# A two-layer encoder on one core: keys of the sample set as one group, sliding attention with 128-row operands, and the experts' small gather taken four at a time

## The chip, the core and the metric

The kernel runs on one core of a Trainium2 chip and takes no part of its work to the host. The metric is the device time of one execution in microseconds. Of the kernel before, three runs were timed: median 4251.25 us, lowest 4249.6 us, highest 4270.22 us.

The core has a matrix engine (TensorE; PE in the profile), a vector engine (VectorE, DVE), a scalar engine (ScalarE, ACT), a general engine (GpSimd, POOL) and an engine that here only issues transfers (SyncE, SP). They run side by side, each in its own order, and wait for each other by semaphores. Each engine's DMA instructions stand in that engine's order too.

## The reference, cut to what matters

Two token sets share the weights: a prompt of 1024 tokens and a sample of 256. Attention is within a set; expert capacity is counted by set.

```python
def diff_attention(q, k, v, lam):           # 4 heads, q and k 2 x 64, v 128
    s = einsum('bqhcd,bkhcd->bhcqk', qblk, k) * scale
    p = softmax(s)
    a = p[:, :, 0] - lam * p[:, :, 1]
    return einsum('bhqk,bkhe->bqhe', a, v)

def sliding_window_attention(q, k, v, sink): # 8 query heads, 2 kv heads of 64, |i-j| <= 128
    # a block of 128 queries against 3 blocks of keys, masked
    m = maximum(max(s), sink); e = exp(s - m)
    pr = e / (sum(e) + exp(sink - m))
    return einsum('bnhgqk,bnkhd->bnqhgd', pr, vb)

def ec_moe(h, w_router, w_gate, w_up, w_down):   # 16 experts
    aff = softmax(h @ w_router); vals, idx = top_k(aff.T, cap)   # cap 128 prompt, 32 sample
    xe = h[idx]
    ye = (silu(xe @ w_gate) * (xe @ w_up)) @ w_down * vals
    return zeros.at[idx].add(ye)

# per layer (DEPTH = 2)
x = x + concat(diff_attention, sliding_window_attention) @ w_out
x = x + ec_moe(rms_norm(x))
x = x + sigmoid(rms_norm(x) @ w_ple_gate) * (p[i] @ w_ple_proj)
```

## The kernel before

A loop over the two layers holds seven stages in a row, each a block that all engines leave together: the input projection, the dense (differential) attention `stage_attend`, the sliding attention `stage_window`, the output projection with the router `stage_mix`, the choice of tokens `stage_choose`, the experts `stage_experts` and the gated embedding `stage_embed`. The order on each engine is written out by hand; no planner reorders it. TensorE gets exact enough products out of its fast 32-bit format by splitting a number into a high part (ScalarE copies it in that format) and a low part (VectorE subtracts).

**Dense attention.** A step is one block of 128 queries of one head: 8 steps of the sample (4 heads, 2 blocks) and then 32 of the prompt. A group is one head's keys in one set, so there are 8 groups. At the first step of a group SyncE loads the keys of the next one (`load_k`, L458) into the single buffer `k_raw`, after a wait for the split of the last ones; ScalarE splits off the high part (`split_k`, L492), VectorE the low one (L548). A group of the sample lasts two steps. Queries come in chunks of up to four blocks (`load_q`, L466). In a step TensorE forms scores (L610, L611) for both halves c = 0 and 1, VectorE takes the maximum (L560), ScalarE the exponential (L508), VectorE combines both halves (L589), TensorE transposes (L620) and multiplies by v (L633).

**Sliding attention.** A unit is one block of 128 queries with one kv head, four query heads at a time; 20 units. All operands (keys, values, sink, masks, queries) are loaded at the stage's start by SyncE (L724 to L738). Keys and queries of 64 components lie on 64 of the 128 partitions, so TensorE's score passes use 64 rows of the array: high query by high keys (L867), high query by low keys (L868), two 128-column mask products of 128 rows (L870), low query by high keys (L872). Behind the scores of a unit stand the value products of the unit two before (L883, 12 of them), then the transposes of the unit one before (L891, 12). Blocks 2 to 7 of the prompt are in a loop, the rest is written out. The weights `w_out` are split in this stage too, in four pieces near its end.

**Experts.** Each expert takes 12 pieces of weights of 1 MB through a ring of four, 160 tokens (128 of the prompt, 32 of the sample) per piece, L1436. GpSimd gathers the 128 rows (L1297) and the 32 rows (L1298) of the next expert's tokens, with an indirect DMA each. TensorE turns them into columns behind the pieces 8 and 9: for each of eight column blocks one transpose of 128 by 128 (`xp`, L1401) and one of 32 by 128 (`xs`, L1402). ScalarE copies the result to `xt` in four parts (L1328).

Of the kernel before, what the change touches and what calls it, by code (L numbers as in the profile page):

```python
# [16 lines left out]
P = 128  # L17
D = 1024
# [367 lines left out]
def stage_attend(nc, sem, layer, io):  # L386


    SETS = ((PROMPT, SAMPLE), (0, PROMPT))
    QT = 4  # L390
    steps, groups, chunks = [], [], []
    for off, S in SETS:
        for h in range(DA_HEADS):
            groups.append((off, S, h, len(steps)))
            for t in range(S // P):
                if t % QT == 0:
                    chunks.append((off, h, t, min(QT, S // P), len(steps)))
                steps.append((off, S, h, t, len(groups) - 1, len(chunks) - 1))
    N = len(steps)
    with ExitStack() as ctx:  # L400
# [25 lines left out]
        at_done, valued, stored = (sem_(n) for n in ("at_done", "valued", "stored"))  # L426
        lam_loaded, lam_dots, lam_exps, lam_chain = (sem_(n) for n in ("lam_loaded", "lam_dots", "lam_exps", "lam_chain"))

        def last_of(g):

            return groups[g + 1][3] if g + 1 < len(groups) else N

        def done_with(j):

            return chunks[j + 1][4] if j + 1 < len(chunks) else N

        def k_turn(n, lag):

            off, S, h, t, g, j = steps[n]
            first = groups[g][3]  # L440
            at_c = {2 + lag: (0,), 3 + lag: (1,)} if S == PROMPT else {lag: (0, 1)}
            return [(g + 1, c) for c in at_c.get(n - first, ())] if g + 1 < len(groups) else []

        def q_turn(n, lag):

            j = steps[n][5]
            when = lag + 1 if chunks[j][3] == QT else lag
            return j + 1 if n - chunks[j][4] == when and j + 1 < len(chunks) else None

        with nc.Block() as block:  # L450
            @block.sync
            def _(sp):
                def load_k(g):
                    off, S, h, _ = groups[g]
                    if g:
                        sp.wait_ge(k_lo_done, 2 * g)
                    for half in range(2):
                        sp.dma_start(k_raw[half * HD:(half + 1) * HD, :, 0:S],  # L458
                                     io["qkT"][h + 4, :, off:off + S].rearrange("(c d) s -> d c s", c=2)).then_inc(k_loaded, 16)

                def load_q(j):
                    off, h, t0, nt, _ = chunks[j]
                    if j >= 2:
                        sp.wait_ge(q_lo_done, j - 1)
                    for half in range(2):
                        sp.dma_start(q_raw[half * HD:(half + 1) * HD, j % 2, :, 0:nt * P],  # L466
                                     io["qkT"][h, :, off + t0 * P:off + (t0 + nt) * P].rearrange("(c d) s -> d c s", c=2)).then_inc(q_loaded[j % 2], 16)
# [8 lines left out]
                for n in range(N):  # L476
                    off, S, h, t, g, j = steps[n]
                    if chunks[j][4] == n and j + 2 < len(chunks):
                        load_q(j + 2)
                    if groups[g][3] == n and g and g + 1 < len(groups):  # L480
                        load_k(g + 1)
                    if n == 1:
                        sp.dma_start(v_p[:], io["v"][0:PROMPT, 0:DA_HEADS * P].rearrange("(k p) d -> p k d", p=P)).then_inc(v_loaded[0], 16)

            @block.scalar
            def _(act):
                def split_k(g, c):
                    S = groups[g][1]
                    act.wait_ge(k_loaded, 32 * (g + 1))
                    if g >= 2:  # L490
                        act.wait_ge(scored[1], last_of(g - 2))
                    act.activation(k_hi[:, g % 2, c, 0:S], k_raw[:, c, 0:S], ACT.Copy).then_inc(k_hi_done, 1)  # L492

                def split_q(j):
                    w = chunks[j][3] * P
# [1195 lines left out]
```

## Time and profile before

| | us |
|---|---|
| timed runs: median (lowest, highest) | 4251.25 (4249.6, 4270.22) |
| profiled execution | 4236.22 |
| its span, first to last instruction | 4234.5 |
| TensorE busy | 3829.2 (90%) |
| VectorE busy | 1417.4 (33%) |
| ScalarE busy | 1111.2 (26%) |
| GpSimd busy | 181.2 (4%) |
| mean granted TensorE clock | 0.921 of full |

Times in the profile are microseconds from the first instruction. "Busy" counts an engine's own instructions; a line in square brackets at the end of a row of the timeline is the idle time of that engine just before it, and what ended it. The granted clock has two levels, 1.2 GHz (0.50) and 2.4 GHz (1.00); a figure between is a mean over a stretch. A matrix product of full 32-bit numbers counts as two records. The stages of the first layer lie about here: projection 0 to 337, dense attention 341 to 557, sliding attention 557 to 804, output projection and choice of tokens to 1037, experts to 1986, embedding to 2120.

### The profile page before, as it was taken

Reading aid. Unit: us, or ns where it says so; the run is one execution under the profiler, and the core shown is the slowest. Engines: PE = TensorE matmul, PEld = TensorE weight load, DVE = VectorE, ACT = ScalarE, POOL = GpSimd, SP = SyncE. Lnnn points to the kernel's source line nnn. Section 1 sums busy time; section 2 is a strip of 40 time slices with the busy share of each in tenths; the row PEclk is TensorE's granted clock in tenths of the full one; section 3 lists DMA queues with packets and bytes.
Section 4 is the critical chain, followed back from the end, with each engine's and each line's share of the span. In section 5 each row is a group of like instructions: output and inputs, shape, how many; then the busy total and the mean of one; then the engine's idle time right before and its main releaser. Section 6 shows DMA issues by size and latency. Waiting matters only on the chain. (4 is left out here: it accounts for less than half of the span.)

```text
span 4234.5 us, 61256 instructions
## 1 busy us (share of the span) xinstructions
PE 3829.2 (90%) x23524; PEld 3426.0 (81%) x23524; DVE 1417.4 (33%) x2528; ACT 1111.2 (26%) x2110; POOL 181.2 (4%) x274
## 2 busy tenths in 40 slices
PE   5995989896999999997969959898969999999978
PEld 4884868783999999997758848687849999999967
DVE  4555943445100000001355559434351001000013
ACT  3224844322100000001432248443221000000013
POOL 0000000000011110110000000000000011110000
PEclk9997967797999999998989979777979999999989
DMA  5213110132887777784342131102238788777743
GB/s 178 64 61 97 41 49 12 57 111 85 271 246 242 241 233 240 245 250 152 114 139 65 59 97 41 51 13 74 103 107 265 244 245 247 242 236 236 244 141 109
DMA packets 541503, 629.72 MB, mean 149 GB/s; under 512 B 26096, under 2 KB 496240, under 8 KB 541296
## 3 DMA queue, kind: packets, MB, share of 16 engines
q1 hardware_dynamic: 529088, 586.09, 43.7%
q0 software_dynamic: 12288, 41.95, 4.4%
q8 instruction: 78, 1.28, 0.1%
q14 instruction: 49, 0.40, 0.0%
HBM read 551.96 MB, written 81.26 MB: 150 GB/s over the span
## 5 line engine op out<-in xcount | busy, mean ns | idle before, releaser
L1436 PE MATMUL e_ps_w<-e_xt,e_w 128*128 128x160 f32 x8192 | 1127.8, 300 | 1.2 <-ACT e_xt L1328 1.2
L1436 PEld LDWEIGHTS e_ps_w<-e_xt,e_w 128*128 128x128 f32 x8192 | 1119.2, 191 | 2.2 <-issue 1.4
L1436 PE MATMUL e_ps_w<-e_hid,e_w 128*128 128x160 f32 x4096 | 580.2, 300 | 0.0
L1436 PEld LDWEIGHTS e_ps_w<-e_hid,e_w 128*128 128x128 f32 x4096 | 560.8, 190 | 2.0
L1380 DVE TENSOR_TENSOR e_hid<-e_ps_w,e_gate 128x320 f32<-128x320 f32 x128 | 62.9, 491 | 932.3 <-PE e_ps_w L1436 932.3
L87 PE MATMUL p_ps_mm<-p_w_hi,p_ht_hi 128*128 128x512 f32 (+1 forms) x800 | 308.5, 386 | 32.6 <-DVE p_w_lo L287 19.7
L1367 DVE TENSOR_SCALAR e_yp<-e_ps_y,vals 128x256 f32<-128x256 f32 x128 | 61.8, 483 | 735.9 <-PE e_ps_y L1412 735.9
L89 PE MATMUL p_ps_mm<-p_w_hi,p_ht_lo 128*128 128x512 f32 (+1 forms) x800 | 300.0, 375 | 0.0
L88 PE MATMUL p_ps_mm<-p_w_lo,p_ht_hi 128*128 128x512 f32 (+1 forms) x800 | 299.3, 374 | 0.0
L1344 ACT ACTIVATE e_gate<-e_ps_w 128x320 f32<-128x320 f32 x128 | 55.9, 437 | 926.9 <-PE e_ps_w L1436 926.9
L1351 ACT ACTIVATE e_yt<-e_ps_w 128x320 f32<-128x320 f32 x128 | 55.9, 437 | 661.9 <-PE e_ps_w L1436 661.9
L610 PE MATMUL d_ps_s<-d_k_hi,d_q_two 128*128 128x512 f32 (+1 forms) x288 | 131.0, 455 | 94.5 <-ACT d_e L508 58.3
L87 PEld LDWEIGHTS p_ps_mm<-p_w_hi,p_ht_hi 128*128 128x128 f32 x800 | 154.1, 193 | 60.8 <-DVE p_w_lo L287 21.5
L883 PE MATMUL w_ps_o<-w_v,w_at 128*128 (+1 forms) x960 | 175.5, 365 | 6.2 <-ACT w_at L782 6.2
L883 PEld LDWEIGHTS w_ps_o<-w_v,w_at 128*128 128x128 f32 x960 | 168.6, 275 | 15.3 <-issue 7.7
L508 ACT ACTIVATE d_e<-d_ps_s,d_neg_max 128x1024 f32<-128x1024 f32 (+1 forms) x160 | 157.6, 985 | 71.6 <-DVE d_neg_max L560 70.6
L560 DVE TENSOR_REDUCE d_neg_max<-d_ps_s 128x1 f32<-128x1024 f32 (+1 forms) x160 | 167.6, 1060 | 25.2 <-PE d_ps_s L611 24.4
L89 PEld LDWEIGHTS p_ps_mm<-p_w_hi,p_ht_lo 128*128 128x128 f32 x800 | 153.6, 192 | 27.6
L88 PEld LDWEIGHTS p_ps_mm<-p_w_lo,p_ht_hi 128*128 128x128 f32 x800 | 154.5, 193 | 24.5
L610 PEld LDWEIGHTS d_ps_s<-d_k_hi,d_q_two 128*128 128x128 f32 x288 | 59.0, 205 | 113.3 <-issue 66.3
L633 PE MATMUL d_ps_o<-d_v_p,d_at 128*128 128x128 f32 x1024 | 133.7, 275 | 0.0
L633 PEld LDWEIGHTS d_ps_o<-d_v_p,d_at 128*128 128x128 f32 x1024 | 128.1, 191 | 5.0
(190 smaller groups left out, 5245.0 us busy)
## 6 DMA issues: line engine op xcount, KB each, us to landing
e_w<-in_w_gate_e SPq DMA_DIRECT2D x128, 1024.0 KB, 5.2
e_w<-in_w_up_e SPq DMA_DIRECT2D x128, 1024.0 KB, 5.7
e_w<-in_w_down_e SPq DMA_DIRECT2D x128, 1024.0 KB, 5.3
p_w_raw<-in_w_in SPq DMA_DIRECT2D x18, 1024.0 KB, 5.4
qkT<-p_qk_st SPq DMA_DIRECT2D x60, 256.0 KB, 2.3
p_x<-y SPq DMA_DIRECT2D x20, 512.0 KB, 3.7
m_x<-y SPq DMA_DIRECT2D x20, 512.0 KB, 4.1
y<-m_x SPq DMA_DIRECT2D x20, 512.0 KB, 2.6
```

The lines of the kernel that those rows point to most:

```text
L87: pe.matmul(out, a[0], b[0], start=first, stop=False)
L88: pe.matmul(out, a[0], b[1], start=False, stop=False)
L89: return pe.matmul(out, a[1], b[0], start=False, stop=last)
L508: act.activation(e[:, n % 2, c, 0:S], ps_s[:, c, 0:S], ACT.Exp, bias=neg_max[:, n % 2, c:c + 1], accum_out=sums[:, n % 4, c:c + 1]).then_i ...
L560: dve.tensor_reduce(neg_max[:, n % 2, c:c + 1], ps_s[:, c, 0:steps[n][1]], AX_X, ALU.max, negate=True).then_inc(max_done[c], 1)
L610: pe.matmul(ps_s[:, c, c0:c0 + cw], q, k_hi[:, g % 2, c, c0:c0 + cw], start=True, stop=False)
L633: mm = pe.matmul(ps_o[:, n % 2, 0:P], at[:, n % 2, k, :], v[:, k, h * P:(h + 1) * P], start=k == 0, stop=k == kb - 1)
L883: mm = pe.matmul(ps_o[:, g, :], at[:, k, g, :], v[:, bass.ds(fb + k, 1), n * HD:(n + 1) * HD].squeeze(1), start=k == 0, stop=k == 2)
L1344: act.activation(gate[:], out, ACT.Silu).then_inc(silu_done, 1)
L1367: dve.tensor_scalar(yp[:, c], ps_y[:, q % 2, 0:CH], io["vals"][:, 0, bass.ds(e, 1)], None, ALU.mult)
L1380: dve.tensor_tensor(hid[:, 2 * q:2 * q + 2, :], ps_w[:, (2 * q + 1) % 4, 0:B2 * SLOTS].rearrange("p (k t) -> p k t", k=B2), gate[:], ALU.m ...
L1436: mm = pe.matmul(ps_w[:, s % 4, m * SLOTS:(m + 1) * SLOTS], w[:, s % RING, k, m * P:(m + 1) * P], (xt if s < 8 else hid)[:, k, :], start=k ...
```

## The change

There are three parts.

1. In the dense attention the four heads' keys of the sample stand side by side in the 1024 columns of one group; its queries come as two chunks of two heads. There are 5 groups instead of 8. Each half c is a transfer of its own, so a load of keys or queries is four transfers instead of two. A scores instruction reads its head's 256 columns at an offset.
2. The operands of the sliding attention have tensors outside the two stages and are loaded by SyncE within the dense stage (11 transfers at step 16 in its order). Keys and queries are loaded twice, on partitions 0 to 63 and 64 to 127; `q_two` holds the high part of the queries on the lower and the low part on the upper half. Two score passes of 128 rows (by high keys and by low keys) take the place of three of 64. The loop is written out; score, maximum and exponential go by halves of a unit (two query heads), and so do the value products; `at` has two buffers; `w_out` is split in eight pieces over units 2 to 17. The semaphores of the two stages are cleared separately, so there is one more clearing between them.
3. In the experts stage the sample's tokens of four experts are gathered by one indirect DMA of 128 rows, turned by eight full transposes per four experts and kept in `xst`; VectorE copies an expert's 32 columns from there to `xt` (`place`). The four rounds are all done by the end of expert 0's piece 5. The choice of tokens writes the list `rows_s4` for it with four more small VectorE instructions and one more for a split copy.

```diff
 def stage_attend(nc, sem, layer, io):
+    steps = [(PROMPT, SAMPLE, h, t, 0, h // 2, h * SAMPLE, (h % 2) * SAMPLE + t * P) for h in range(DA_HEADS) for t in range(ST)]
+    steps += [(0, PROMPT, h, t, 1 + h, 2 + 2 * h + t // QT, 0, (t % QT) * P) for h in range(DA_HEADS) for t in range(PT)]
...
                 def load_k(g):
                     if g:
                         sp.wait_ge(k_lo_done, 2 * g)
                     for half in range(2):
-                        sp.dma_start(k_raw[half * HD:(half + 1) * HD, :, 0:S],
-                                     io["qkT"][h + 4, :, off:off + S].rearrange("(c d) s -> d c s", c=2)).then_inc(k_loaded, 16)
+                        for c in range(2):
+                            to = k_raw[half * HD:(half + 1) * HD, c, :]
+                            if g:
+                                sp.dma_start(to, io["qkT"][g + 3, c * HD:(c + 1) * HD, 0:PROMPT]).then_inc(k_loaded, 16)
+                            else:
+                                sp.dma_start(to.rearrange("d (h s) -> d h s", h=DA_HEADS),
+                                             io["qkT"][4:8, c * HD:(c + 1) * HD, PROMPT:ROWS].rearrange("h d s -> d h s")).then_inc(k_loaded, 16)
...
+                    if n == 16:
+                        for half in range(2):
+                            rows = slice(half * HD, (half + 1) * HD)
+                            sp.dma_start(io["w_k_raw"][rows].rearrange("d h b t -> d h (b t)"), io["qkT"][12].rearrange("(h d) t -> d h t", d=HD)).then_inc(next_loaded, 16)
+                            for u in range(2):
+                                sp.dma_start(io["w_q_raw"][rows, u], io["qkT"][8 + 2 * u:10 + 2 * u, :, 0:P].rearrange("c (g d) t -> d (c g) t", d=HD)).then_inc(next_loaded, 16)
+                        for lo, nb, r0 in ((1, 8, 0), (10, 2, PROMPT)):
+                            sp.dma_start(io["w_v"][:, lo:lo + nb, :], io["v"][r0:r0 + nb * P, 512:640].rearrange("(b p) d -> p b d", p=P)).then_inc(next_loaded, 16)
...
 def stage_window(nc, sem, layer, io):
-                            pe.matmul(out, q_hi[:, n, g, :], kh, start=True, stop=False)
-                            pe.matmul(out, q_hi[:, n, g, :], kl, start=False, stop=False)
-                            for side, c0 in ((0, 0), (1, 2 * P)):
...
-                            mm = pe.matmul(out, q_lo[:, n, g, :], kh, start=False, stop=True)
...
+                    for g in (2 * c, 2 * c + 1):
+                        pe.matmul(ps_s[:, g, 0:W3], q_two[:, b, g, :], kh, start=True, stop=False)
+                        for side in range(2):
+                            pe.matmul(ps_s[:, g, 2 * side * P:(2 * side + 1) * P], identb[:], masks[:, side, t, :], start=False, stop=False, skip_group_check=True)
+                        mm = pe.matmul(ps_s[:, g, 0:W3], q_two[:, b, g, :], kl, start=False, stop=True)
...
+                for u in range(N + 2):
+                    if u < N:
+                        scores(u, 0)
+                    if u >= 2:
+                        value(u - 2, 0)
+                    if 1 <= u <= N:
+                        turn(u - 1)
+                    if u < N:
+                        scores(u, 1)
+                    if u >= 2:
+                        value(u - 2, 1)
...
 def stage_experts(nc, sem, layer, io):
-                    nc.gpsimd.indirect_dma_start(xs[:], None, io["h"], bass.IndirectOffsetOnAxis(ap=is_g[0:CAP_S, 0:1], axis=0)).then_inc(gathered, 16)
+                def gather_four(r):
+                    if r >= 2:
+                        pool.wait_ge(x_turned, 2 * r)
+                    nc.gpsimd.indirect_dma_start(xs[:, r % 2, :], None, io["h"], bass.IndirectOffsetOnAxis(ap=io["rows_s4"][:, r:r + 1], axis=0)).then_inc(io["gathered_s"][r % 2], 16)
...
+                def place(e, need):
+                    if need:
+                        dve.wait_ge(xt_done, need)
+                    dve.tensor_copy(xt[:, :, P:SLOTS], xst[:, :, bass.ds(e, 1), :].squeeze(2)).then_inc(xs_placed, 1)
...
-                    for k in range(B2):
-                        c = slice((2 * g + k) * P, (2 * g + k + 1) * P)
-                        pe.transpose(ps_x[:, g % 2, k * SLOTS:k * SLOTS + P], xp[:, c], io["ident"][:])
-                        mm = pe.transpose(ps_x[:, g % 2, k * SLOTS + P:(k + 1) * SLOTS], xs[:, c], io["ident"][0:CAP_S, 0:CAP_S])
+                    for k in range(4):
+                        c = slice((4 * g + k) * P, (4 * g + k + 1) * P)
+                        mm = pe.transpose(ps_x[:, g, k * P:(k + 1) * P], xp[:, c], io["ident"][:])
```

SyncE at the start of the dense stage; `d_lam_v` are the four lambda vectors, `d_v_s` the sample's values. Before:

```order
L466 DMA d_q_raw<-qkT 64x2x256 x2
L458 DMA d_k_raw<-qkT 64x2x256 x2
L472 ISA
L472 DMA d_lam_v<-in_lambda_q 128x64
L472 DMA d_lam_v<-in_lambda_k 128x64
L472 DMA d_lam_v<-in_lambda_q 128x64
L472 DMA d_lam_v<-in_lambda_k 128x64
L466 DMA d_q_raw<-qkT 64x2x256 x2
L458 DMA d_k_raw<-qkT 64x2x256 x2
```

After:

```order
L463 DMA d_q_raw<-qkT 64x2x256 x4
L450 DMA d_k_raw<-qkT 64x4x256 x4
L469 ISA
L469 DMA d_lam_v<-in_lambda_q 128x64
L469 DMA d_lam_v<-in_lambda_k 128x64
L469 DMA d_lam_v<-in_lambda_q 128x64
L469 DMA d_lam_v<-in_lambda_k 128x64
L463 DMA d_q_raw<-qkT 64x2x256 x4
L448 DMA d_k_raw<-qkT 64x1024 x4
```

The second load of keys, which was the sample's second head, is the prompt's first head in the changed kernel, and stands at the same place.

TensorE in the middle of the sliding attention: the last of four query heads' scores, then values and transposes. Before:

```order
L867 MATMUL w_ps_s<-w_k_hi,w_q_hi 128x384
L868 MATMUL w_ps_s<-w_k_lo,w_q_hi 128x384
L870 MATMUL w_ps_s<-w_masks,w_identb 128x128 x2
L872 MATMUL w_ps_s<-w_k_hi,w_q_lo 128x384
L883 MATMUL w_ps_o<-w_v,w_at 128x64 x12
L891 MATMUL w_ps_t<-ident,w_e 128x128 x12
```

After (the last query head of the first half, then what follows):

```order
L847 MATMUL w_ps_s<-w_k_hi,w_q_two 128x384
L849 MATMUL w_ps_s<-w_masks,w_identb 128x128 x2
L850 MATMUL w_ps_s<-w_k_lo,w_q_two 128x384
L862 MATMUL w_ps_o<-w_v,w_at 128x64 x6
L873 MATMUL w_ps_t<-ident,w_e 128x128 x12
L847 MATMUL w_ps_s<-w_k_hi,w_q_two 128x384
```

One 384-column pass per query head is gone. Of the twelve value products, six stayed ahead of the transposes and six moved behind the second half of the scores, and the transposes moved in between the two halves.

TensorE in the experts stage, where the next expert's tokens are turned, between two pieces of the down weights. Before:

```order
L1436 MATMUL e_ps_w<-e_hid,e_w 128x160 x16
L1401 MATMUL e_ps_x<-ident,e_xp 128x128
L1402 MATMUL e_ps_x<-ident,e_xs 128x32
L1401 MATMUL e_ps_x<-ident,e_xp 128x128
L1402 MATMUL e_ps_x<-ident,e_xs 128x32
L1401 MATMUL e_ps_x<-ident,e_xp 128x128
L1402 MATMUL e_ps_x<-ident,e_xs 128x32
L1401 MATMUL e_ps_x<-ident,e_xp 128x128
L1402 MATMUL e_ps_x<-ident,e_xs 128x32
L1411 MATMUL e_ps_y<-ident,e_yt 128x128
```

After (behind piece 8, and behind piece 9):

```order
L1478 MATMUL e_ps_w<-e_hid,e_w 128x160 x16
L1427 ISA
L1432 MATMUL e_ps_x<-ident,e_xp 128x128 x4
L1478 MATMUL e_ps_w<-e_hid,e_w 128x160 x16
L1432 MATMUL e_ps_x<-ident,e_xp 128x128 x4
L1451 MATMUL e_ps_y<-ident,e_yt 128x128
```

The four 32-row transposes (with 32 columns of identity) between the large ones are no longer there; those of four experts stand together as `e_xs 128x128 x8`, four times in all, ahead of and within expert 0.

## Rows read from the trace of the kernel before

**Rows 1.** Page, part 2: granted TensorE clock in 40 slices.

```profile
PEclk9997967797999999998989979777979999999989
```

**Rows 2.** Stretches: start:end, length, busy (count) by engine, PEclk, DMA share, GB/s.

```profile
347.18:393.63 46.45, 16.84 (x64) 14.16 (x64) 20.59 (x55) 18.78 (x56) 0.00 (x0) 0.54 0.54 139
393.63:556.70 163.07, 154.99 (x1040) 137.98 (x1040) 143.45 (x177) 127.03 (x211) 0.00 (x0) 0.98 0.17 39
556.70:570.41 13.71, 0.00 (x0) 0.03 (x1) 1.98 (x3) 2.21 (x3) 1.24 (x6) 0.63 0.87 165
570.41:804.36 233.95, 228.28 (x1120) 182.55 (x1120) 87.43 (x204) 98.43 (x223) 0.00 (x0) 0.68 0.09 28
1053.47:1985.89 932.42, 918.26 (x6640) 894.61 (x6640) 95.79 (x196) 90.84 (x193) 85.70 (x122) 0.99 0.78 239
2461.26:2508.66 47.40, 17.02 (x64) 14.34 (x64) 20.59 (x55) 18.67 (x56) 0.00 (x0) 0.54 0.53 135
2671.06:2684.98 13.92, 0.00 (x0) 0.03 (x1) 1.98 (x3) 2.20 (x3) 1.25 (x6) 0.57 0.86 163
2684.98:2904.56 219.58, 213.91 (x1120) 172.13 (x1120) 87.43 (x204) 98.21 (x223) 0.00 (x0) 0.73 0.09 30
```

**Rows 3.** Timeline (start us, us), dense stage, sample set: SyncE's issues.

```profile
341.25 1.37 SPq L466 DMA_DIRECT2D d_q_raw<-qkT  x2
...
377.81 1.26 SPq L458 DMA_DIRECT2D d_k_raw<-qkT  x2
```

**Rows 4.** Timeline, same stretch, ScalarE: the K splits that waited.

```profile
363.91 0.72 ACT L492 ACTIVATE d_k_hi<-d_k_raw 128x256 fp32r<-128x256 f32 x2 [4.35 <-DMA d_k_raw<-qkT]
...
373.05 0.72 ACT L492 ACTIVATE d_k_hi<-d_k_raw 128x256 fp32r<-128x256 f32 x2 [2.35 <-DMA d_k_raw<-qkT]
...
386.19 2.00 ACT L492 ACTIVATE d_k_hi<-d_k_raw 128x1024 fp32r<-128x1024 f32 x2 [6.38 <-DMA d_k_raw<-qkT]
```

**Rows 5.** Timeline, window stage, TensorE: a unit at full clock.

```profile
657.14 0.34 PE L867 MATMUL w_ps_s<-w_k_hi,w_q_hi 64*128 x1
657.32 0.33 PE L868 MATMUL w_ps_s<-w_k_lo,w_q_hi 64*128 x1
657.58 0.29 PE L870 MATMUL w_ps_s<-w_masks,w_identb 128*128 x2
657.79 0.44 PE L872 MATMUL w_ps_s<-w_k_hi,w_q_lo 64*128 x1
658.08 0.33 PE L867 MATMUL w_ps_s<-w_k_hi,w_q_hi 64*128 x1
...
660.04 2.89 PE L883 MATMUL w_ps_o<-w_v,w_at 128*128 x24
662.76 1.48 PE L891 MATMUL w_ps_t<-ident,w_e 128*128 128x128 f32 x12
...
668.11 2.89 PE L883 MATMUL w_ps_o<-w_v,w_at 128*128 x24
```

**Rows 6.** Stretches of the window stage: scores, values, transposes, scores, values.

```profile
603.06:609.68 6.62, 6.62 (x21) 3.77 (x20) 1.53 (x5) 3.19 (x6) 0.00 (x0) 0.50 0.00 0
609.68:614.86 5.18, 5.18 (x26) 5.18 (x25) 1.87 (x4) 1.33 (x5) 0.00 (x0) 0.50 0.09 27
614.86:617.55 2.69, 2.69 (x13) 2.36 (x13) 0.42 (x1) 0.00 (x0) 0.00 (x0) 0.50 0.00 0
618.30:621.60 3.30, 3.30 (x19) 2.04 (x18) 1.47 (x5) 1.37 (x3) 0.00 (x0) 1.00 0.02 5
621.87:627.04 5.17, 5.17 (x25) 5.17 (x25) 1.90 (x4) 2.24 (x9) 0.00 (x0) 0.50 0.08 25
```

**Rows 7.** Timeline, experts stage, TensorE: half of one turn of tokens.

```profile
1210.01 0.27 PE L1401 MATMUL e_ps_x<-ident,e_xp 128*128 128x128 f32 x1
...
1211.69 4.61 PE L1436 MATMUL e_ps_w<-e_hid,e_w 128*128 128x160 f32 x32
```

**Rows 8.** Timeline, TensorE: the first transpose of the experts stage.

```profile
1047.61 0.48 PE L1401 MATMUL e_ps_x<-ident,e_xp 128*128 128x128 f32 x1 [10.91 <-DMA e_xs<-h,e_is_g]
```

More of the change, by code:

```diff
@@ L657, in stage_window @@
     N = TILES * SW_KV
+    units = [(t, n) for t in range(TILES) for n in range(SW_KV)]
+    KEYS = ((1, 5, 0), (5, 9, 4 * P), (10, 12, PROMPT))
     with ExitStack() as ctx:
@@ L698, in first_block, with parts_for @@
         def first_block(t):
-            return t if not isinstance(t, int) or t < 8 else t + 1
-        def steps(eng, step):
-            for t in range(2):
-                for n in range(2):
-                    step(t, n, 2 * t + n, lambda k, u=2 * t + n: u - k >= 0)
-            with eng.Fori(2, 8) as t:
-                for n in range(2):
-                    step(t, n, t * 2 + n, lambda k: True)
-            for u in range(16, N + 3):
-                step(u // 2, u % 2, u, lambda k, u=u: u - k < N)
+            return t if t < 8 else t + 1
+        def parts_for(t):
+            return 1 if t < 3 else 2 if t < 8 else 3
         with nc.Block() as block:
@@ L741, in step @@
+                for u in range(N):
+                    if u >= 2:
+                        load_q(u)
+                    if u % 2 == 1 and u // 2 < KD:
+                        m = u // 2
                         if m >= 2:
                             sp.wait_ge(w_lo_done, m - 1)
-                        sp.dma_start(w_raw[:, m % 2], io["w_out"][bass.ds(layer, 1), m * WK * P:(m + 1) * WK * P, :].squeeze(0).rearrange("(k p) n -> p k n", p=P)).then_inc(w_loaded[m % 2], 16)
-                steps(sp, step)
+                        sp.dma_start(w_raw[:, m % 2, :], io["w_out"][bass.ds(layer, 1), m * P:(m + 1) * P, :].squeeze(0)).then_inc(w_loaded[m % 2], 16)
@@ new lines, in value @@
+                def value(u, half):
+                    t, n = units[u]
+                    fb = first_block(t)
+                    if half == 0:
+                        pe.wait_ge(at_done, u + 1)
+                        if u >= 1:
+                            pe.wait_ge(stored, u)
+                    for g in (2 * half, 2 * half + 1):
+                        for k in range(3):
+                            mm = pe.matmul(ps_o[:, g, :], at[:, u % 2, k, g, :], v[:, fb + k, n * HD:(n + 1) * HD], start=k == 0, stop=k == 2)
+                    if half:
+                        mm.then_inc(valued, 1)
@@ L1254, in source, with chunk @@
             return io[name][bass.ds(layer * E + e, 1), :, q * CH:(q + 1) * CH].squeeze(0).rearrange("(k p) f -> p k f", p=P)
+        def chunk(e, g):
+            return g if isinstance(e, int) and e == 0 else e * 2 + 8 + g
         def experts(eng, body):
@@ L1382, in body @@
                             split(q - 1)
+                    if more:
+                        place(e + 1, 10 if first else 0)
                     for q in range(3):
@@ L1619, in encoder @@
         io.update(own)
[L1620 removed]
+        io["gathered_s"] = [ctx.enter_context(nc.semaphore(f"gathered_s{b}")) for b in range(2)]
+        io.update(ident=ident, logits=logits, vals=vals, rows=rows, rows_s4=rows_s4, eps=small[:, 4:5], lam_init=small[:, 0:2], lam_rest=small[:, 2:4])
         with nc.Block() as block:
```

426 lines of the change are left out of this document (217 added, 209 removed).

## The prediction

> **What bounds the kernel now.** I read the stretches by stage first, then the timeline of the engine that a stage waits for, and the granted clock last, as it is what the busy figures do not show.
>
> Three different limits meet the three parts. In the sample's steps of the dense stage TensorE works 16.84 of 46.45 us and VectorE 20.59 [rows 2]: nobody is the bound, the eight steps are a chain that waits. The longest waits are ScalarE's for the keys of the next head: 4.35, 2.35 and 6.38 us, 13.1 together [rows 4]. The last of them is a load issued at 377.81 whose split starts at 386.19, 8.4 us later [rows 3, 4].
>
> In the sliding stage TensorE is busy 228.28 of 233.95 us (213.91 of 219.58 in layer 1), while ScalarE has 98.43 and VectorE 87.43 [rows 2]. With 20 units that is 4.9 and 4.4 us a unit for them, and 11.7 for TensorE. But a unit takes TensorE 8.07 us where the clock is full (values to values, 660.04 to 668.11 [rows 5]) and 14.5 where it is at half (603.06 to 617.55 [rows 6]). The stage's mean clock is 0.68 and 0.73, against 0.98 and 0.99 in the dense and experts stages [rows 2]; in the page it shows as the sevens and sixes between nines [rows 1]. In front of the stage stand 13.7 us (13.9) in which TensorE has nothing, since all operands are loaded there, at 165 GB/s [rows 2].
>
> In the experts stage TensorE is busy 918.26 of 932.42 us at clock 0.99, and the DMA engines 0.78 at 239 GB/s [rows 2]: TensorE is the bound, transfers are near. What it does beside the weights' products counts in full.
>
> **Dense stage, sample (about -10.5 us, -11.5 in layer 1).** Gone are the three waits, 13.1 us, and three turns of keys, each a split of two by 0.36 us on ScalarE [rows 4] and about as long on VectorE, 1.5 us a turn, 4.5 in all. Against that, the first score comes later: keys of four heads are four transfers instead of two behind four of queries instead of two. SyncE needs 1.37 us for two [rows 3], so 2.7 us for four more, and the split is of 1024 columns (1.0 us, two are 2.00 [rows 4]) instead of 256, 0.65 more on ScalarE and as much on VectorE: 4 us. The four lambda vectors stand behind the same four transfers, so they do not add. What is late next is the load of the prompt's first keys. It waits until both low splits are done, and takes some 8.4 us as above; ScalarE wants it two steps later, 2 by 2.3 us, so 3.5 us are waited. -13.1 - 4.5 + 4 + 3.5 = -10.1. If every wait were hidden it would be -17, and if the new load came as late as the three old ones together, -2. I take -10.5 and 1 us more in layer 1, whose stretch is 0.95 us longer [rows 2].
>
> The 11 new transfers at step 16 lie in SyncE's order behind the load of the third head's keys and ahead of the queries of step 20, whose loads are issued a chunk early. They take SyncE some 6 us, by 0.63 each [rows 3]; the dense stage moves 39 GB/s at share 0.17 [rows 2], and its steps take over 4 us each. I cost them at nothing; uncovered they would be 20 us a layer (3 MB at the 165 GB/s of the loads before the sliding stage). GpSimd's nine memsets (six before, 1.24 us) lie beside the first splits.
>
> **In front of the sliding stage (-9.6 and -9.8 us).** With the operands there, the gap is the one more clearing of semaphores (I put 0.4), a split of queries (half of VectorE's and ScalarE's 2 us there), one of keys on both engines and the hand-overs: ScalarE 0.6 and 1.06, VectorE 1.22 behind it, 4.1 us in all, instead of 13.7 and 13.9 [rows 2].
>
> **Sliding stage (-72 and -58 us).** A query head's scores are four pieces: 0.18 us from the first pass to the second, 0.26 to the masks, 0.21 for them, 0.29 for the third pass, 0.94 in all (657.14 to 658.08 [rows 5]). The first pass goes, since the one before the masks keeps its 0.26: 0.76. Four heads save 0.72 us a unit; values (2.72) and transposes (1.42) stay as they are [rows 5], and more changes between kinds cost perhaps 0.05. That is 7.4 us a unit at full clock. The other engines' 4.9 and 4.4 us stay below it, and w_out's splits, 15 us of ScalarE's 98, are now spread. Per half of a unit the way from the last score through maximum and exponential to the transposes has the values and the next scores before it, 2.9 us, which covers it by about one.
>
> Then the clock. TensorE is without a gap here and still at half for long. The 3.3 us at full begin right behind transposes, which fill all rows (614.86 to 617.55, then 618.30 to 621.60 at 1.00), and behind those scores it is 0.50 again [rows 6]. The scores are the one kind of work in the kernel that uses 64 of 128 rows. The dense stage, with the same kinds of work at full height, holds 0.98 for 163 us, and the experts 0.99 for 932 [rows 2]. So I take it that full-height scores no longer let it fall, and that it is at full from the first transposes on. The gap of 4.1 us before the stage will still drop it, as the 13.7 us do. By the Trainium skill ("TensorE: Matmul & The Clock Gate", Part 1: The HAM clock gate) the clock is released by how busy TensorE is; by that rule the height would not matter, which is the first rival below. The trace does not agree with it here: 5.17 of 5.17 us busy at 0.50 [rows 6].
>
> 20 units by 7.4 are 148 us. Add 7 for the first 1.2 units at half (13.1 us each: 14.5 less four passes of 0.32), 4 for the filling of the chain and 3 for waits at its end: 162. Against 233.95 and 219.58 [rows 2] that is -72 and -57.6.
>
> **Choice and experts (-34 us a layer).** Before expert 0: five more small VectorE instructions, +0.6. The first transpose waited 10.91 us for the small gather, the second of the two [rows 8]; now the large one alone releases TensorE, but two rounds of 128 rows are queued behind it, and the copy by ScalarE and `place` come on top: -4 to +5, I take -1. A turn of tokens was two by 1.68 us (1210.01 to 1211.69 [rows 7]); eight transposes of 128 by 128 now take 0.94, by the 0.118 of the twelve in 1.42 us [rows 5]: -2.42 by 15 turns, -36.3. Rounds 1 to 3 add 3 by 0.94, +2.8. `place` runs behind expert e's last gate-and-up product, four pieces of 4.4 us ahead of its use; cover gone it would cost 0.5 us an expert. GpSimd issues one DMA less per expert. Sum -33.9 a layer.
>
> **Sum.** 22 + 19.4 + 129.6 + 67.8 = 238.8 us. From the profiled execution, 4236.2 us (1.7 more than its span), this leaves 3997. The median shown, 4251.25, is 0.35% above that execution; so 4011 for a median, and I say 4010.
>
> **Rivals.**
> *The clock stays as it is in the sliding stage* (TensorE was fully busy, so its rows were not the reason). For it: half clock also covers stretches of values, at 128 rows [rows 6]. Against: full clock everywhere else. Units then shrink from 11.7 and 11.0 us by 7.4 in 8.07, to 214.5 and 201.4 us: -37.6 instead of -129.6, 92 us less gain, 4102.
> *The experts are held by the transfers.* Their 12 MB per expert now have 55 instead of 57.4 us, so some 250 GB/s with the gathers. For it: 0.78 and 239 already [rows 2]. Against: TensorE waits hardly ever. The 68 us would not come: 4078.
> *Slower.* The same transfers, but with weights coming so late that TensorE idles long enough for the clock to fall, as it does before the sliding stage. Place: pieces 0 to 3 behind each turn. Price: each us of products at half clock takes one more us. It decides from 240 us on, 7.5 us per expert of 55, that is when a seventh of the stage is at half; at a fifth it would be 4300. Against: 932 us at 0.99 [rows 2], with loads started three pieces ahead.
> *The change doesn't do what it says* in one part: the loads at step 16 delay the dense stage by their 20 us a layer and eat the gain in front of the next: 4050.
>
> **How the numbers follow.** Forecast 0.70 (3975 to 4045: dense part within -2 and -17 a layer, the units 7.3 to 7.7 us, the start of the experts within 9 us), clock as before 0.14, transfers 0.06, loads at step 16 0.05, slower 0.03, other 0.02. To hold 8 in 10 the range goes from 3968 up to 4080, which leaves out the clock's case. A measurement tells 0.5%, about 21 us, from no change: faster 0.96, same 0.01, slower 0.03.
>
> **What would show it.** Right: the sliding stage at a clock of 0.93 or more and about 162 us long, in front of it 4 us; first score to first prompt score 36 us, with one wait of 2 to 5 us for keys; experts at 55.0 us each and clock 0.99. Wrong: clock 0.7 in the sliding stage, or waits of TensorE for exponentials there; waits of TensorE for `e_w`; a wait for `d_q_raw` about step 20.

## The result, and the profile after

The changed kernel takes 3934.35 us (median of four runs, 3932.72 to 3935.45) against 4258.02 us of the kernel before: a ratio of 0.9238, 95% interval 0.921 to 0.9265. The direction was forecast, the size was not: 4010 us was said, with 3968 as the low end. The profiled execution's span fell from 4234.5 to 3931.1 us, by 303 us where the sum had 239.

By stretches, first layer and second, in us (each from the start or end of one of TensorE's instructions to that of another; those of before as in [rows 2] where they stand there. [rows 2] ends the dense stage 0.4 us and the sliding stage 0.5 us behind TensorE's last instruction, at 556.29 and 803.90, so these two rows moved by that much less and the gap by 0.4 us more):

| stretch | before | after | moved by | forecast |
|---|---|---|---|---|
| projection's end to first dense score | 10.5, 10.4 | 17.8, 17.3 | +7.4, +7.0 | +4 |
| first score to first prompt score | 46.45, 47.40 | 22.48, 22.58 | -24.0, -24.8 | -14.5, -15.5 |
| rest of the dense stage | 163.1, 162.4 | 161.1, 162.2 | -2.0, -0.2 | 0 |
| gap before the sliding stage | 13.71, 13.92 | 3.95, 3.96 | -9.8, -10.0 | -9.6, -9.8 |
| sliding stage | 233.95, 219.58 | 144.03, 144.62 | -89.9, -75.0 | -72, -57.6 |
| sliding stage's end to the last turn of the lists | 232.4, 235.5 | 232.6, 233.5 | +0.3, -2.0 | 0 |
| from there to the first expert product | 17.2, 17.3 | 15.8, 16.4 | -1.4, -0.9 | -0.4 |
| experts, first product to last transpose | 918.4, 918.0 | 880.6, 881.0 | -37.7, -36.9 | -33.5 |

Of the 64 us that the span fell by beyond the sum, 35 are in the two sliding stages, 12 in the sample's steps with their start, 8 in the experts; the rest is spread.

The page of the profile after, part 2, the granted clock in 40 slices:

```profile
PEclk9998999998999999998979989899889999999989
```

The sevens and sixes of [rows 1] are gone. The stretches of the changed kernel, with the columns of [rows 2]: sample steps, gap, sliding stage, experts of the first layer, then the first three of the second:

```profile
352.52:375.00 22.48, 14.71 (x65) 11.45 (x65) 17.95 (x46) 15.38 (x46) 0.00 (x0) 0.70 0.78 216
536.10:540.05 3.95, 0.00 (x0) 0.03 (x1) 1.98 (x3) 2.47 (x4) 2.00 (x9) 0.99 0.33 124
540.05:684.08 144.03, 131.22 (x1040) 117.47 (x1040) 86.41 (x209) 98.23 (x228) 0.00 (x0) 0.94 0.21 60
932.56:1812.00 879.44, 879.44 (x6538) 877.92 (x6539) 97.10 (x207) 83.60 (x168) 67.28 (x92) 1.00 0.80 252
2307.77:2330.35 22.58, 14.90 (x64) 11.88 (x65) 18.08 (x47) 15.48 (x46) 0.00 (x0) 0.65 0.79 218
2492.53:2496.49 3.96, 0.01 (x1) 0.03 (x1) 1.98 (x3) 2.46 (x4) 2.01 (x9) 0.92 0.37 128
2496.49:2641.11 144.62, 132.91 (x1040) 118.56 (x1040) 86.35 (x209) 98.33 (x228) 0.00 (x0) 0.92 0.20 59
```

Two things are to be seen. The clock in the sliding stage went from 0.68 and 0.73 to 0.94 and 0.92, as forecast. And TensorE is busy 131 of 144 us there: it works less than my 7.4 us a unit, and now it waits. The timeline of TensorE in the changed kernel (start, length; in brackets the idle time before and who ended it) shows two units:

```profile
656.38 0.42 PE L847 MATMUL w_ps_s<-w_k_hi,w_q_two 128*128 128x384 f32 x1
656.64 0.29 PE L849 MATMUL w_ps_s<-w_masks,w_identb 128*128 128x128 bf16 x2
656.73 0.42 PE L850 MATMUL w_ps_s<-w_k_lo,w_q_two 128*128 128x384 f32 x1
656.99 0.33 PE L847 MATMUL w_ps_s<-w_k_hi,w_q_two 128*128 128x384 f32 x1
...
657.52 1.45 PE L862 MATMUL w_ps_o<-w_v,w_at 128*128 128x64 f32 x12
658.80 1.48 PE L873 MATMUL w_ps_t<-ident,w_e 128*128 128x128 f32 x12
660.04 0.42 PE L847 MATMUL w_ps_s<-w_k_hi,w_q_two 128*128 128x384 f32 x1
...
664.34 1.52 PE L862 MATMUL w_ps_o<-w_v,w_at 128*128 128x64 f32 x12 [0.61 <-DVE mix L813]
...
673.00 0.42 PE L847 MATMUL w_ps_s<-w_k_hi,w_q_two 128*128 128x384 f32 x1
```

Two heads' scores take 1.14 us (656.38 to 657.52), 0.57 a head, where 0.94 stood before [rows 5] and 0.76 was forecast. Six values take 1.28, twelve transposes 1.24. Two units take 12.96 us (660.04 to 673.00) with one wait of 0.61, so 6.2 a unit without it.

### The profile page after: what moved, and what is told of

Same layout as the page of the kernel before. It is cut to its first block and busy times, and to the rows that moved or that the text cites. A ratio compares the mean times of both kernels' runs of the same rounds, so it can differ in the third digit from the quotient of the medians.

```text
span 3931.1 us, 59898 instructions
## 1 busy us (share of the span) xinstructions
PE 3561.2 (91%) x23172; PEld 3265.4 (83%) x23172; DVE 1421.0 (36%) x2564; ACT 1098.0 (28%) x2056; POOL 156.4 (4%) x224
## 5 line engine op out<-in xcount | busy, mean ns | idle before, releaser
L862 PEld LDWEIGHTS w_ps_o<-w_v,w_at 128*128 128x128 f32 x960 | 120.5, 197 | 16.2 <-issue 14.8
L862 PE MATMUL w_ps_o<-w_v,w_at 128*128 128x64 f32 x960 | 120.6, 277 | 12.1 <-DVE mix L813 12.1
L87 PE MATMUL m_ps_o<-w_out_hi,m_mt_hi 128*128 128x512 f32 x320 | 127.4, 398 | 0.0
```

Source lines behind the costliest of these rows:

```text
L87: pe.matmul(out, a[0], b[0], start=first, stop=False)
L862: mm = pe.matmul(ps_o[:, g, :], at[:, u % 2, k, g, :], v[:, fb + k, n * HD:(n + 1) * HD], start=k == 0, stop=k == 2)
```

## The experiments

Ten kernels were run. The first six settle what each part is worth in the stretches of TensorE, the others go after what the sum had wrong. All but one start from the changed kernel, median 3934.35.

**Half the rows again.** The scores get the three passes of before, on 64 rows, within the new order:

```diff
-    pe.matmul(ps_s[:, g, 0:W3], q_two[:, b, g, :], kh, start=True, stop=False)
+    pe.matmul(ps_s[:, g, 0:W3], q_two[0:HD, b, g, :], kh[0:HD], start=True, stop=False)
+    pe.matmul(ps_s[:, g, 0:W3], q_two[0:HD, b, g, :], kl[0:HD], start=False, stop=False)
...
-    mm = pe.matmul(ps_s[:, g, 0:W3], q_two[:, b, g, :], kl, start=False, stop=True)
+    mm = pe.matmul(ps_s[:, g, 0:W3], q_low[:, b, g, :], kh[0:HD], start=False, stop=True)
```

> The changed kernel, with each query head's scores of the sliding stage again in three passes of 64 rows (high by high, high by low, low by high, all on partitions 0 to 63); schedule by halves, loads, and everything else as changed. Theory A (a pass that leaves half of the rows idle lets the clock fall, and each change of height costs some 0.1 us): the stage's clock falls from 0.94 to 0.70-0.78, a unit takes 8 to 8.5 us at full clock and over 14 at half, the stage 200 to 230 us instead of 144, the kernel some 4050 to 4100 us. Theory B (the new order by halves holds the clock, whatever the height): clock 0.93 or more, the stage 144 plus 20 units by 1.5 to 2 us, about 175 to 184 us, the kernel about 4005 us.

Measured: 4143.94 us, the median of three that lie from 4105.74 to 4151.48; the slowest of them is the profiled one. In it the sliding stage takes 263.85 and 248.18 us, more than before the change. Its stretch in both layers, and TensorE's timeline where the clock happens to be full:

```profile
542.00:805.85 263.85, 261.40 (x1120) 198.37 (x1120) 85.89 (x209) 98.51 (x228) 0.00 (x0) 0.59 0.11 33
2615.89:2864.07 248.18, 244.89 (x1120) 187.14 (x1120) 85.38 (x209) 98.51 (x228) 0.00 (x0) 0.65 0.11 35
```

```profile
623.87 0.44 PE L851 MATMUL w_ps_s<-w_k_hi,w_q_low 64*128 64x384 f32 x1
624.15 0.34 PE L847 MATMUL w_ps_s<-w_k_hi,w_q_two 64*128 64x384 f32 x1
624.33 0.33 PE L848 MATMUL w_ps_s<-w_k_lo,w_q_two 64*128 64x384 f32 x1
624.59 0.28 PE L850 MATMUL w_ps_s<-w_masks,w_identb 128*128 128x128 bf16 x2
624.80 0.44 PE L851 MATMUL w_ps_s<-w_k_hi,w_q_low 64*128 64x384 f32 x1
625.17 1.55 PE L863 MATMUL w_ps_o<-w_v,w_at 128*128 128x64 f32 x12
```

The mean clock is 0.59 although TensorE is busy 261 of 264 us. Theory B falls: the order by halves does not hold the clock. Theory A is right in kind and missed in size: it had a clock of 0.70 to 0.78, a stage of 200 to 230 us and a kernel of 4050 to 4100.

**Three passes of full height.** Theory A says the height counts, not the number of passes:

```diff
     pe.matmul(ps_s[:, g, 0:W3], q_two[:, b, g, :], kh, start=True, stop=False)
+    pe.matmul(ps_s[:, g, 0:W3], q_two[:, b, g, :], kl, start=False, stop=False)
```

> The changed kernel with a third pass per query head, also of 128 rows (the product by the low keys is added twice, ahead of the masks and behind them, so the scores differ a little from the reference). Theory A (height, not the number of passes): clock stays at 0.94 or more; a head then takes 0.17 + 0.17 + 0.10 + 0.26 = 0.70 us at full clock instead of the 0.94 of three passes of 64 rows, a unit 7.0 us, the stage 144 + 20 by 0.7 = 158 us, the kernel 3962. Rival C (what holds the clock is the smaller share of score passes in the mix): the clock falls to below 0.85 and the stage takes over 175 us. Rival D (a change of height costs nothing, the passes of before were just slow): a head takes 0.85 us or more at full clock, the stage over 166 us.

Measured: 3944.24 us, the sliding stages 152.1 and 150.5 us, the clock 0.94 and 0.98:

```profile
541.74:693.86 152.12, 145.95 (x1120) 128.76 (x1120) 86.53 (x209) 98.32 (x228) 0.00 (x0) 0.94 0.19 56
2503.48:2654.02 150.54, 141.69 (x1120) 125.66 (x1120) 86.54 (x209) 98.31 (x228) 0.00 (x0) 0.98 0.19 57
```

Rivals C and D fall. A head takes 0.71 us at full clock (605.49 to 606.20 in its timeline). It costs 8 us in the first layer and 6 in the second and not 14. In the first TensorE's busy time grew by 14.7 us, of which 6.6 fell into what had been idle time (the waits for `mix` sank from 12.1 to 6.4 us over both layers); in the second the clock was higher too, 0.98 against 0.92.

**The kernel before, padded.** The decisive one: the old kernel in everything, but keys and queries lie on 128 partitions, the upper 64 zero.

```diff
-        k_hi, k_lo = sb("k_hi", [HD, SW_KV, NB, P], F32R), sb("k_lo", [HD, SW_KV, NB, P], F32R)
+        k_hi, k_lo = sb("k_hi", [P, SW_KV, NB, P], F32R), sb("k_lo", [P, SW_KV, NB, P], F32R)
...
+                for upper in (k_hi, k_lo, q_hi, q_lo):
+                    last = nc.gpsimd.memset(upper[HD:P].bitcast(F32), 0.0)
```

> The kernel before, with one change: in the sliding stage keys and queries (high and low) lie on all 128 partitions, the upper 64 filled with zeros by GpSimd once a layer, so its three score passes have 128 rows; order, loads, dense stage and experts as before, same result. Theory A (the height of the instruction is what counts, not what the rows hold, nor the order by halves): clock 0.93 or more there, a head's scores 0.70 us at full clock, a unit 6.5 to 6.8 us, the stage 145 to 155 us instead of 233 and 219, the kernel 4090 to 4110 us. Rival E (rows that hold zeros count as idle): the clock stays at 0.68 to 0.75 and the stage takes 180 us or more, the kernel over 4160. Rival B (the new order holds the clock): the same as E. If GpSimd's zeros take longer than the 13.7 us of the loads in front of the stage, that gap grows.

Measured: 4087.34 us, a ratio of 0.9597 (0.9561 to 0.9634) to the kernel before. The sliding stage, and one unit of TensorE with the heads that begin at 641.87 and 646.43:

```profile
569.28:723.91 154.63, 146.34 (x1120) 131.00 (x1120) 85.04 (x203) 97.85 (x223) 0.00 (x0) 0.92 0.13 43
```

```profile
641.87 0.34 PE L873 MATMUL w_ps_s<-w_k_hi,w_q_hi 128*128 x1
642.04 0.33 PE L874 MATMUL w_ps_s<-w_k_lo,w_q_hi 128*128 x1
642.22 0.28 PE L876 MATMUL w_ps_s<-w_masks,w_identb 128*128 x2
642.32 0.42 PE L878 MATMUL w_ps_s<-w_k_hi,w_q_lo 128*128 x1
642.58 2.79 PE L889 MATMUL w_ps_o<-w_v,w_at 128*128 x24
645.20 1.48 PE L897 MATMUL w_ps_t<-ident,w_e 128*128 128x128 f32 x12
646.43 0.42 PE L873 MATMUL w_ps_s<-w_k_hi,w_q_hi 128*128 x1
...
649.33 2.79 PE L889 MATMUL w_ps_o<-w_v,w_at 128*128 x24
```

The same passes, in the same order, with twice the rows, half of them zeros: 154.6 and 154.5 us instead of 233.5 and 219.1. The clock is 0.92 instead of 0.68 (rival E falls), and at full clock, against [rows 5], a head takes 0.71 instead of 0.94, the values 2.62 instead of 2.72, the transposes 1.23 instead of 1.42, the unit 6.75 instead of 8.07 us. The stage and the unit came as theory A had them, the kernel 3 us below its range. So height alone has two prices. About 0.1 us is lost at each change between instructions of 64 and of 128 rows: twice a head around the masks, once ahead of the values and once behind the transposes, ten times for the 1.32 us of a unit. And the clock falls. The clock's part of the 79 and 65 us is what is left when 20 units by 1.3 us are taken off, an estimate of 53 us in the first layer and 38 in the second.

**Loads in the stage.** The 11 loads move back from step 16 of the dense stage to the start of the sliding stage.

> The changed kernel with its 11 loads of the sliding stage's operands issued by SyncE at that stage's start instead of at step 16 of the dense stage. If the early loads cost the dense stage nothing: the dense stage keeps its length within 1 us, and the gap before the first sliding score grows from 4.0 to 18-21 us (about 3.2 MB at the 165 GB/s seen there, and the splits), so 28 to 34 us for both layers, the kernel 3962 to 3968. If the early loads delay the dense stage: it gets 3 us or more a layer shorter, and the kernel stays under 3958.

Measured: 3963.8 us. The gap is 21.03 and 21.04 us instead of 3.96, the dense stage from the first prompt score on 161.1 and 161.1 against 161.1 and 162.2. The early loads cost the dense stage nothing that can be seen and are worth 17 us a layer by this stretch; the medians differ by 29.5 us for both layers. That is more than the 9.8 and 10.0 that the change gained there, because the keys and queries are loaded twice: without the early loads the gap would have grown.

**The experts of before**, with the rest as changed:

> The changed kernel with the experts stage and the choice of tokens of before: each expert's 32 rows gathered and turned by itself. If a turn costs 1.68 us by two and 0.10 us more in the product behind each half, because the 32-row transposes change the height, against 0.43 by two: 2.7 us by 15, less 2.8 for three rounds, plus about 1 at the start: 38 to 39 us a layer, the kernel 4011. If the two were my 2.42 us without the price of the change: 34 us a layer, 4002. If the experts are held by the transfers: less than 20 us a layer.

Measured: 4014.61 us, 80.3 more. The experts take 918.7 and 918.0 us, the way to them 17.3 and 18.1. The turn of tokens in the changed kernel, against [rows 7]:

```profile
1359.58 0.60 PE L1432 MATMUL e_ps_x<-ident,e_xp 128*128 128x128 f32 x4
1360.02 4.51 PE L1478 MATMUL e_ps_w<-e_hid,e_w 128*128 128x160 f32 x32
1364.37 0.60 PE L1432 MATMUL e_ps_x<-ident,e_xp 128*128 128x128 f32 x4
```

Half a turn is 0.44 us (1359.58 to 1360.02) instead of 1.68, and the piece behind it 4.51 instead of 4.61: the 32-row transposes paid for changes of height too. 2 by 1.34 is 2.7 us an expert where I had 2.42.

**The dense groups of before**, with the rest as changed:

> The changed kernel with the dense stage's groups of before (keys of the sample head by head, 8 groups, two transfers per load); the loads at step 16 stay. If the sample group is what moved this stretch: first score 7.4 us sooner after the projection's end (10.5 instead of 17.8), first score to first prompt score 46 instead of 22.5 us, so 16 to 18 us a layer more, the kernel 3967 to 3970. If part of that gain comes from the other parts (a better clock carried over, other neighbours in the DMA queues), less than 12 us a layer.

Measured: 3963.85 us. The sample's stretch is 46.3 and 46.6 us again and the first score comes 10.3 us after the projection. By stretches the whole gain of 16 to 17 us a layer belongs to the sample's group; the medians differ by 29.5 for both.

**Two raw buffers.** The same again, but the next keys are loaded a group earlier:

```diff
-                        sp.wait_ge(k_lo_done, 2 * g)
+                        sp.wait_ge(k_lo_done, 2 * g - 2)
...
-                    if groups[g][3] == n and g and g + 1 < len(groups):
-                        load_k(g + 1)
+                    if groups[g][3] == n and g + 2 < len(groups):
+                        load_k(g + 2)
```

> As the kernel with the groups of before, but the raw keys have two buffers and each load is issued a group earlier, so that no step waits for keys, while all splits of the keys stay head by head. If the drained chain behind each wait for keys is what cost (29.6 us of TensorE idle before, of which ScalarE's waits show only 13.1): first score to first prompt score falls from 46 to 24-29 us, while the first score stays at 10.5 us, so the kernel 3925 to 3938, as fast as the changed one or a little faster. If the splits between the steps cost as much as the waits: 33 to 38 us, the kernel 3945 to 3955.

Measured: 3937.82 us (4 runs), first score to first prompt score 33.1 and 32.2 us. The first layer's stretch lies by "the splits cost as much", the total at the upper end of "the drained chain". Against the kernel with the groups of before, the loads a group earlier are worth 13.2 and 14.4 us (46.34 to 33.12, 46.56 to 32.19). ScalarE's waits for keys in that kernel are 13.4 and 14.5 us: a wait was worth its length, and nothing was hidden behind it.

What separates 33.1 from the changed kernel's 22.5 is not the turns alone. First, the first exponential stands behind the four lambda vectors in ScalarE's and VectorE's order. VectorE's row of this kernel waits for them, that of the changed kernel does not:

```profile
350.43 0.29 DVE L583 TENSOR_TENSOR d_lam_v<-d_lam_v 128x128 f32<-128x128 f32 x1 [3.19 <-DMA d_lam_v<-in_lambda_k]
```

```profile
353.51 0.29 DVE L574 TENSOR_TENSOR d_lam_v<-d_lam_v 128x128 f32<-128x128 f32 x1
```

From the first score to the first exponential pass 5.50 us (346.95 to 352.45) against 3.02 (352.52 to 355.54), in the second layer 4.01 against 3.01. That is 2.5 and 1.0 us which belong to no turn. The rest, 8.2 and 8.6 us, is at the turns, by their splits. TensorE's rows of this kernel at the turn to the second head:

```profile
354.74 0.55 PE L625 MATMUL d_ps_s<-d_k_hi,d_q_two 128*128 128x256 f32 x1 [0.81 <-ACT d_e L523]
355.09 0.41 PE L626 MATMUL d_ps_s<-d_k_lo,d_q_two 128*128 128x256 f32 x1
357.33 0.58 PE L625 MATMUL d_ps_s<-d_k_hi,d_q_two 128*128 128x256 f32 x1 [1.82 <-DVE d_k_lo L563]
```

And VectorE's:

```profile
355.67 0.69 DVE L569 SCALAR_TENSOR_TENSOR d_q_two<-d_q_raw,d_q_two 64x512 fp32r<-64x512 f32 x1
356.39 0.42 DVE L575 TENSOR_REDUCE d_neg_max<-d_ps_s 128x1 f32<-128x256 f32 x1
356.85 0.76 DVE L563 TENSOR_TENSOR d_k_lo<-d_k_raw,d_k_hi 128x256 fp32r<-128x256 f32 x2
358.16 0.42 DVE L575 TENSOR_REDUCE d_neg_max<-d_ps_s 128x1 f32<-128x256 f32 x1 [0.55 <-PE d_ps_s L626]
```

The next head's scores wait for the low split of its keys, which stands behind the maximum of the step running; then VectorE waits for those scores, 0.55 us, and ScalarE for its maximum. The overlap of two steps is lost at each turn. There are four turns, to three heads and to the prompt; 8.2 us over four is 2.0 each, not 1.5 over three. Some of it may be clock: it was 0.50 over this stretch and 0.70 in the changed kernel, where it rose at 365.9, and no run separates the two.

**First head's keys first.** Two transfers bring head 0's keys ahead of the others', split apart:

> The changed kernel with the first head's keys of the sample loaded and split ahead of the other three heads' (two transfers first, own semaphore; then four; split in four pieces on each engine instead of two). If the later first score is the price of the bytes (1 MB of keys at 190 GB/s, 5.4 us) and of splitting 1024 columns: first score 4 to 7 us sooner, of which 1 to 3 us are lost again to the other heads' split within the steps: 2 to 5 us a layer, the kernel 3925 to 3930. If it was the issue time of four transfers (2.6 us), which is now six: no gain, 3934 or more.

Measured: 3939.83 us, 5.5 more than the changed kernel. The first score did come sooner, by 5.4 us (12.45 instead of 17.84). Two transfers fewer ahead of it are 1.3 us of issue, so the later start was in the main bytes and width. But the stretch behind it grew from 22.5 and 22.6 to 31.0 and 32.8. A part of that is again the lambda vectors, which now stand behind six transfers of keys:

```profile
351.87 0.29 DVE L582 TENSOR_TENSOR d_lam_v<-d_lam_v 128x128 f32<-128x128 f32 x1 [3.97 <-DMA d_lam_v<-in_lambda_k]
```

The first exponential starts 6.28 us behind the first score instead of 3.02, and so comes only 2.1 us sooner after the projection's end. The rest is the prompt's keys. TensorE's first score, then its wait for the values, and ScalarE's for the prompt's keys:

```profile
347.62 0.58 PE L626 MATMUL d_ps_s<-d_k_hi,d_q_two 128*128 128x256 f32 x1 [12.45 <-DVE d_k_lo L563]
366.24 0.80 PE L649 MATMUL d_ps_o<-d_v_s,d_at 128*128 128x128 f32 x2 [4.70 <-DMA d_v_s<-v]
```

```profile
364.47 1.06 ACT L506 ACTIVATE d_k_hi<-d_k_raw 128x1024 fp32r<-128x1024 f32 x1 [4.27 <-DMA d_k_raw<-qkT]
```

The last low split now ends later within the steps, so SyncE issues the prompt's keys at 357.08 instead of 353.63, and the sample's values, which stand behind that wait in its order, later too. In this kernel the wait that I had feared for the changed one (3.5 us for the prompt's keys) is real; in the changed kernel it was 0.53.

**Two moves in the sliding stage.** The waits for `mix` sit behind the low split of `w_out`:

```diff
+                    if u >= 3 and u % 2 == 1 and u // 2 - 1 < KD:
...
+                        dve.tensor_tensor(w_lo[:, m, :], w_raw[:, m % 2, :], w_hi[:, m, :].bitcast(F32), ALU.subtract).then_inc(w_lo_done, 1)
                     if u < N:
                         maximum(u, 1)
-                    if u >= 3 and u % 2 == 1 and u // 2 - 1 < KD:
...
+                    if u in (3, 5):
+                        split_k(u // 2)
```

> The changed kernel, sliding stage alone: VectorE does its low split of w_out before the maximum of the second half instead of behind it, so that the product with the reciprocals (line 813) is not behind that split; and the keys' second and third part are split at the end of units 2 and 4 on ScalarE, 3 and 5 on VectorE, instead of 0 and 1. If those stand where TensorE waits (0.6 us every second unit for mix, and 1 to 3 us in units 0 and 1): 5 + 3 us a layer less, the kernel 3918. If TensorE then waits as long for the second half's exponentials: 0 to 3 us a layer, 3928 to 3934.

Measured: 3902.25 us (3900.62 to 3903.06), twice the gain expected. The stage takes 130.47 us:

```profile
542.23:672.70 130.47, 127.25 (x1040) 115.10 (x1040) 87.65 (x209) 97.82 (x228) 0.00 (x0) 0.96 0.22 66
```

TensorE's idle time fell from 12.8 to 3.2 us, which is the 8 expected and some more; its busy time fell as well, from 131.2 to 127.3, at a clock of 0.96 instead of 0.94. So a gap that goes may give clock back as well; that is read from this stretch, no run isolates it, and I had not priced it.

**Both sides.** To these two moves come keys loaded half by half, each with its semaphore, and the sample's values ahead of the wait:

> The changed kernel with the sliding stage's two moves (low split of w_out ahead of the second maximum, later parts of the keys split in units 2 to 5), and in the dense stage the keys' four transfers half c by half c with a semaphore each, so that the first split waits for half of the 1 MB, and the sample's values loaded ahead of the wait for the next keys. If the bytes of the keys set the first score: 2 to 3 us sooner, and 0.7 us for the values: 3 us a layer on top of the 16 of the two moves, the kernel 3895. If it was another thing (issue, lambda vectors), 3900 to 3903.

Measured: 3898.07 us (3896.43 to 3899.15, 6 runs), a ratio of 0.9148 (0.9122 to 0.9174) to the kernel before. The first score comes 14.9 and 14.5 us after the projection instead of 17.8 and 17.3, of which 1 us is given back ahead of the first exponential (4.11 us behind the first score instead of 3.02). It is the fastest run here; that it beats the kernel with the two moves alone, by 0.1%, cannot be told from two separate jobs.

## Why the prediction was wrong, step by step

*The clock* was right in mechanism: half-height scores let it fall, full height holds it, and [rows 6] with TensorE fully busy at 0.50 was the row to trust. Padding shows it with nothing else changed. The second layer's 0.92 is just under the 0.93 I had named. By the Trainium skill ("TensorE: Matmul & The Clock Gate", Part 1: The HAM clock gate) the gate follows how busy TensorE is. Taken as busy time it fails here: 261 of 264 us busy at 0.59 with 64 rows, 146 of 155 busy at 0.92 with 128.

*The unit at full clock* is the step that failed: "0.76" a head and "values (2.72) and transposes (1.42) stay as they are". It measured 0.57, 2.56 and 1.24; a unit 6.2 instead of 7.4 us, 24 us a layer. The term left out was the price of a change between 64 and 128 rows; the rows for it stood in [rows 5], where the masks' 0.21 and the 0.26 ahead of them fell to 0.10 and 0.18 in the padded kernel, once their neighbours had their height. The Trainium skill ("TensorEngine Tiling (Array Packing)", Tiling Modes, Key Properties) says that changing the tiling mode drains TensorE. The padded kernel fits that, with some 0.1 us a change saved; that it is a drain, no run shows.

*The filling and the waits at the end* were 14 us; measured are 144.0 less 20 by 6.2, so 20. Of them TensorE was idle 12.8 us: ten waits for `mix`, 6.1 us, as a faster unit exposes VectorE; 2.0 for a low split of keys; and 4.7 for exponentials in the first three units, which the prediction had named as a sign of being wrong. The clock was at half for 17 of the first 24 us as well. With both, 18 us a layer too much was forecast.

*Dense stage, sample*: forecast -10.5 and -11.5, measured -16.6 and -17.9 with the start. The start was too cheap, 4 for 7.4 and 7.0: I took issue time and width of the split, and left out that 1 MB of keys takes 5.4 us to land behind the queries. ScalarE's rows of the changed kernel show it, first queries, then keys:

```profile
344.73 1.06 ACT L507 ACTIVATE d_q_two<-d_q_raw 128x1024 fp32r<-128x1024 f32 x1 [9.35 <-DMA d_q_raw<-qkT]
...
350.15 2.00 ACT L501 ACTIVATE d_k_hi<-d_k_raw 128x1024 fp32r<-128x1024 f32 x2 [4.37 <-DMA d_k_raw<-qkT]
```

Measured to the first exponential the start cost less, 5.5 and 5.1 us, because before the change that one waited for the lambda vectors, 4.83 us behind the first score instead of 3.02; this I had not seen. The waits were right (13.1 for 13.2). The turns were too cheap (4.5 for some 8), and the late prompt keys did not come: 3.5 charged, 0.53 measured, because the low splits that free the raw buffer are all done before the first step ends.

*Gap and loads at step 16*: right, 3.95 us against 4.1, and nothing lost in the dense stage. The price named for uncovered loads, 20 us a layer, was 17 when they were put back.

*Experts*: -33.5 forecast, -37.7 and -36.9 measured, for the same left-out price. The rival that transfers hold them fell: 252 GB/s were moved and TensorE was busy all 879.44 us. It was so before, too: the window of [rows 2] runs 14 us past the last transpose at 1971.82, and these are its idle time. The other rivals did not occur either; the range left out everything better than 3968, as each term had been bounded by what goes and none by what the neighbours of the removed instructions lose.

What stays open is what in a pass of 64 rows the clock reacts to. In every kernel here that has such passes they stand among instructions of 128 rows, so the idle rows and the stalls at the changes go together; the runs show only that rows of zeros in a 128-row instruction are enough to hold the clock.

## What to carry to other kernels

Where a matrix product uses half the rows between products of full height, in a stage that TensorE bounds, pad it with zeros before anything else: here that alone was worth 4%, more than half of a change that took a new schedule. When an instruction is removed, ask what the ones beside it will then cost, and don't keep their old times. A wait is worth its length, but a split or copy between dependent steps costs the overlap of the steps as well. And an earlier first instruction gains nothing while the next step of the chain waits for something else, as the first exponential did here.

## What the hardware showed unasked

A step between instructions of 64 and 128 rows costs TensorE about 0.1 us at full clock, with 32-row transposes as well (4.61 us instead of 4.51 for the piece behind one). A stretch in which TensorE hardly rests can run at half clock for most of its time (0.59 over 264 us with 261 busy). In the kernel before, zeros in the unused rows lifted the clock from 0.68 to 0.92. Four transfers of 256 KB brought 1 MB of keys 5.4 us after the queries ahead of them.
